# Residual stream with the tokens on the partitions: norm statistics from ScalarE's accumulated squares, y stationary in the output projection, normalised x turned by the DMA crossbar

**Trace summary.** The page is one execution under the profiler, slowest core; times in us unless marked ns, Lnnn a source line. Parts: engine busy times, 40 slices in busy tenths (PEclk is TensorE's granted clock), DMA queues, the critical chain, the costliest instruction groups (busy, mean ns, idle before and its releaser), DMA issues.

```text
span 527.5 us, 10110 instructions; the slowest of 8 cores (525.4 to 527.5 us)
## 1 busy us (share of the span) xinstructions
PE 492.0 (93%) x2832; PEld 277.0 (53%) x2832; DVE 322.7 (61%) x480; ACT 293.9 (56%) x535; POOL 166.0 (31%) x250
## 2 busy tenths in 40 slices
PE   1569999899999999999999999999999999999972
PEld 0225555455555555555555555555555555555562
DVE  0353656833686657665756766586557667664565
ACT  3362345464755665657475656647564755654563
POOL 3311211201631631244145127313512451253080
PEclk9798999999999999999999999999999999999998
DMA  7999992000000000006957403100100110011024
GB/s 214 184 178 221 180 258 79 2 0 2 1 1 1 2 2 0 2 0 96 160 106 121 80 2 56 28 1 30 62 31 0 67 67 0 2 72 59 1 108 153
DMA packets 10293, 34.66 MB, mean 66 GB/s; under 512 B 896, under 2 KB 4352, under 8 KB 8832
## 3 DMA queue, kind: packets, MB, share of 16 engines
q0 software_dynamic: 3728, 17.04, 19.5%
q1 hardware_dynamic: 6512, 16.98, 9.4%
HBM read 42.67 MB, written 8.39 MB: 97 GB/s over the span
## 4 chain that ended last, share of the span: by engine, by line
PE 88%; DMA 3%; issue 2%; DVE 2%; ACT 2%; POOL 1%; DVEq 0%; SPq 0%; ACTq 0%; POOLq 0%
PE bank L418 62%; PE bank L466 20%; PE bank L475 3%; PE bank L433 2%; DMA win<-w_in 2%; PE bank L452 1%; DMA x_sb<-xT 1%; POOL x_sb L735 1%; DVE ob L661 1%; DVE s L623 1%; DVE xs L577 0%; ACT L502 0%; ACT bl L557 0%; ACT L557 0%; ACT pn L502 0%
## 5 line engine op out<-in xcount | busy, mean ns | idle before, releaser
L418 PE MATMUL bank<-xs,win 128*128 128x416 bf16 (+2 forms) x1920 | 359.5, 341 | 9.3 <-DMA win<-w_in 5.3
L418 PEld LDWEIGHTS bank<-xs,win 128*128 128x128 bf16 x1920 | 189.1, 99 | 161.3 <-issue 16.9
L466 PE MATMUL bank<-y,wout 128*128 128x416 bf16 (+3 forms) x704 | 123.6, 321 | 1.5 <-POOL y L724 1.5
L735 POOL TENSOR_TENSOR x_sb<-x_sb,ob 128x832 f32<-128x832 f32 (+2 forms) x36 | 73.8, 2054 | 61.2 <-DVE ob L661 61.1
L466 PEld LDWEIGHTS bank<-y,wout 128*128 128x128 bf16 x704 | 67.7, 98 | 45.7 <-issue 1.8
L724 POOL TENSOR_TENSOR y<-c,sz 128x416 bf16<-128x416 f32 (+2 forms) x40 | 43.7, 1092 | 141.5 <-DVE c L606 92.1
L545 ACT ACTIVATE ob<-bank,par_sb 128x416 f32<-128x416 f32 (+3 forms) x88 | 50.0, 568 | 57.6 <-PE bank L466 54.2
L599 DVE SCALAR_TENSOR_TENSOR c<-ch,par_sb,c 128x416 f32<-128x416 f32 (+2 forms) x80 | 63.4, 792 | 15.8 <-ACT c L516 11.5
L577 DVE SCALAR_TENSOR_TENSOR xs<-x_sb,par_sb,pn 128x416 bf16<-128x416 f32 (+1 forms) x80 | 57.4, 756 | 25.1 <-ACT pn L505 24.7
L516 ACT ACTIVATE c<-ch,par_sb 128x416 f32<-128x416 f32 (+2 forms) x40 | 29.2, 730 | 71.2 <-DVE ch L590 71.2
L590 DVE TENSOR_TENSOR ch<-c,bank 128x416 f32<-128x416 f32 (+1 forms) x40 | 23.4, 586 | 67.6 <-PE bank L452 59.3
(11 more groups left out here) (33 smaller groups left out, 235.4 us busy)
## 6 DMA issues: line engine op xcount, KB each, us to landing
x_sb<-xT SPq DMA_DIRECT2D x10, 832.0 KB, 14.6
win<-w_in POOLq DMA_DIRECT2D x7, 1024.0 KB, 14.4
oT<-x_sb SPq DMA_DIRECT2D x16, 416.0 KB, 2.5
wout<-w_out POOLq DMA_DIRECT2D x4, 1024.0 KB, 30.9
win<-w_in POOLq DMA_DIRECT2D x7, 512.0 KB, 17.0
win<-w_in POOLq DMA_DIRECT2D x6, 256.0 KB, 11.7
oT<-x_sb SPq DMA_DIRECT2D x4, 384.0 KB, 2.4
wpool<-w_pool POOLq DMA_DIRECT2D x1, 256.0 KB, 16.0
```

The lines of the kernel that those rows point to most:

```text
L418: mm = e.matmul(b[:, f:W], lhsT=win_sb[j][:, q, k, :], rhs=xs_of(l, i)[:, k, f:], start=(k == 0), stop=(k == KC - 1))
L466: mm = e.matmul(bank[:, cols], lhsT=wout_sb[:, m, k, :], rhs=y_of(l, i)[:, k, cols], start=(k == order[0]), stop=(k == late))
L735: e.tensor_tensor(out=x_sb[:, i, m:m + r, cols], in0=x_sb[:, i, m:m + r, cols], in1=ob_sb[:, slot_of(n):slot_of(n) + r, cols], op=ALU.add) ...
```

**Starting point.**

| | before |
|---|---|
| median of 3 runs (lowest, highest) | 529.74 us (529.18, 530.51) |
| profiled execution, its own time | 529.07 us |
| its span, slowest core | 527.5 us (cores 525.4 to 527.5) |
| PE busy | 492.0 us, 93%, 2832 matmuls |
| DVE busy | 322.7 us, 61% |
| ACT busy | 293.9 us, 56% |
| POOL busy | 166.0 us, 31% |
| DMA | 34.66 MB, mean 66 GB/s |

**Computes.**

```python
def rmsnorm(x, g):
    inv = lax.rsqrt(jnp.mean(x * x, axis=-1, keepdims=True) + 1e-6)
    return x * inv * g

for l in range(2):                                  # DEPTH; D_MODEL = 1024
    proj = rmsnorm(x, pre_norm[l]) @ w_in[l]        # 1024 -> 3072
    b_a, c_a, h_a, z_a, u_b, z_b = split(proj, 6)   # 512 columns each
    y_a = b_a * causal_conv3(c_a * h_a, conv_w[l], conv_b[l]) * silu(z_a)
    y_b = multiscale_pool(u_b, w_pool[l], pool_scale[l]) * silu(z_b)   # windows 2, 4, 8, 16
    x = x + rmsnorm(concat(y_a, y_b) @ w_out[l], post_norm[l])
```

**Change tried.** x lies with the tokens on the partitions, in parts of 128 tokens (and one of 32, the halo) by 1024 channels; tiles are 416, 512, 384, 384 and 384 tokens wide. A sum of squares is one ScalarE activation with an accumulator (PQ, OM), GpSimd makes the reciprocal root of a column of 128 (PR, OR), and VectorE scales x into bf16 (XT), which a DMA transpose turns into the layout of the projections. The first two tiles of layer 0 are turned by TensorE instead (TR) and copied by ScalarE. In OM a slice of y is stationary and 512 columns of w_out stream. VectorE multiplies the bank by the gain (og) and adds to x (OX). Bank rotation goes from 6 to 8 banks; the gains are loaded as 128 equal rows; w_out of layer 1 is asked for after block 3 of layer 1's first tile, both halves together.

```diff
-W = 416
-NT = T // W
+SUB = 128
+WIDTHS = (416, 512, 384, 384, 384)
+NT = len(WIDTHS)
...
+def parts_of(i):
+    first = sum(WIDTHS[:i])
+    at = 0
+    out = []
+    while at < WIDTHS[i]:
+        if first + at < HALO:
+            out.append((0, HALO, None))
+            at = HALO
+        else:
+            out.append((at, SUB, (first + at - HALO) // SUB))
+            at += SUB
+    return out
...
+def by_pe(l, i):
+    return l == 0 and i < 2
...
+    def norm(l, p, i, at):
+        due.append([at, ("PQ", l, p, i)])
+        due.append([at + 1, ("PR", l, p, i)])
+        due.append([at + 2, ("XT", l, p, i)])
+        if by_pe(l, i):
+            due.append([at + 4, ("TR", l, p, i)])
...
-    NB, NOB, NSQ = 6, 12, 4
+    NB = 8
...
             @block.sync
+                    elif kind == "XT" and not by_pe(l, i):
+                        at, rows, _ = PARTS[i][p]
+                        e.wait_ge(xt_done, nXT[s])
+                        if l * NT + i >= 3:
+                            pl, pi = before(l, i, 3)
+                            e.wait_ge(group_done, nG[("BZ", pl, blocks_of(pl, pi)[-1], pi)])
+                        e.dma_start_transpose(out=xs_of(l, i)[:, :, at:at + rows],
+                                              in_=xt_sb[nXT[s] % 2][0:rows, :]).then_inc(turn_of(s)[0], 16)
...
             @block.tensor
+                    if kind == "TR":
+                        rows = PARTS[i][b][1]
+                        n = nXT[("XT", l, b, i)]
+                        e.wait_ge(xt_done, n)
+                        free_bank(s)
+                        for k in range(KC):
+                            mm = e.transpose(turn_bank(s)[:, k, 0:rows], xt_sb[n % 2][0:rows, 128 * k:128 * k + 128],
+                                             ident_sb[0:rows, 0:rows])
+                        mm.then_inc(group_done, 1)
+                    elif kind == "WM":
+                        for _ in range(32):
+                            e.matmul(banks[7][:, 0:128], lhsT=ones_sb[:], rhs=ones_sb[:], start=True, stop=True)
...
-                            mm = e.matmul(bank[:, cols], lhsT=wout_sb[:, m, k, :], rhs=y_of(l, i)[:, k, cols],
+                            mm = e.matmul(bank[0:rows, :], lhsT=y_of(l, i)[:, k, at:at + rows],
+                                          rhs=wout_sb[:, k, HALF * h:HALF * h + HALF],
                                           start=(k == order[0]), stop=(k == late))
                         mm.then_inc(group_done, 1)
-                    elif kind == "SM":
-                        n = nSM[s]
-                        m, cols = part_of(l, b, i)
-                        if m == 0 and n > KC:
-                            e.wait_ge(post_ln, n // KC)
-                        e.wait_ge(sq_done, n)
-                        e.matmul(post_bank[:, cols], lhsT=ones_sb[:], rhs=sq_sb[n % NSQ][:, cols], start=(m == 0),
-                                 stop=(m == KC - 1)).then_inc(sq_summed, 1)
...
             @block.scalar
+                        e.activation(out=squares_sb[0:rows, :], in_=x_of(b, i), func=AF.Square, scale=1.0 / 32,
+                                     accum_out=pre_sb[0:rows, nPQ[s] - 1, 0:1]).then_inc(pre_summed, 1)
+                    elif kind == "TR":
+                        at, rows, _ = PARTS[i][b]
+                        e.wait_ge(group_done, nG[s])
+                        e.activation(out=xs_of(l, i)[:, :, at:at + rows], in_=turn_bank(s)[:, :, 0:rows],
+                                     func=AF.Copy).then_inc(xs_copied, 1)
...
-                        e.activation(out=bl_sb[:, cols], in_=post_bank[:, cols], func=AF.Ln, scale=1.0 / D,
-                                     bias=pc(PC_EPS)).then_inc(post_ln, 1)
-                        e.wait_ge(post_ln, n)
-                        e.activation(out=bl_sb[:, cols], in_=bl_sb[:, cols], func=AF.Exp,
-                                     scale=-0.5).then_inc(post_rstd, 1)
+                        e.activation(out=squares_sb[0:rows, HALF * (b % 2):HALF * (b % 2) + HALF], in_=bank_of(s)[0:rows, :], func=AF.Square,
+                                     scale=1.0 / 32,
+                                     accum_out=post_sb[0:rows, at, b % 2:b % 2 + 1]).then_inc(om_summed, 1)
...
             @block.vector
+                        e.scalar_tensor_tensor(out=xt_sb[n % 2][0:rows, :], in0=x_of(b, i),
+                                               scalar=pre_sb[0:rows, q - 1, 2:3], op0=ALU.mult, in1=gpre_sb[0:rows, :],
+                                               op1=ALU.mult).then_inc(xt_done, 1)
...
+                    elif kind == "OM":
+                        n = nOR[("OR", l, b // 2, i)]
+                        rows, h = PARTS[i][b // 2][1], b % 2
+                        e.wait_ge(om_summed, nOM[s])
+                        e.wait_ge(d_gpost, 16 * (l + 1))
+                        if n > 2:
+                            e.wait_ge(x_added, x_added_by(results[n - 3]))
+                        e.tensor_tensor(out=og_sb[n % 2][0:rows, HALF * h:HALF * h + HALF], in0=bank_of(s)[0:rows, :],
+                                        in1=gpost_sb[0:rows, HALF * h:HALF * h + HALF],
+                                        op=ALU.mult).then_inc(og_done, 1)
                     elif kind == "OX":
+                        n = nOX[s]
+                        rows, r = PARTS[i][b][1], halves_of(l, b, i)
+                        e.wait_ge(post_rstd, n)
+                        e.wait_ge(og_done, 2 * n)
+                        for h in range(r):
+                            cols = slice(D // r * h, D // r * (h + 1))
+                            e.scalar_tensor_tensor(out=x_of(b, i)[:, cols], in0=og_sb[n % 2][0:rows, cols],
+                                                   scalar=post_sb[0:rows, n - 1, 4:5], op0=ALU.mult,
+                                                   in1=x_of(b, i)[:, cols], op1=ALU.add).then_inc(x_added, 1)
...
             @block.gpsimd
+                    if kind == "LQ":
+                        e.dma_start(out=win_sb[0][:, b, :, :], in_=w_in[0, 0, :, b, :, :]).then_inc(d_w0[b], 16)
...
                     elif kind == "LO":
                         if l > 0:
-                            e.wait_ge(group_done, nG[("OM", l - 1, 4 * b + 3, NT - 1)])
-                        e.dma_start(out=wout_sb[:, 4 * b:4 * b + 4, :, :],
-                                    in_=w_out[l, :, 4 * b:4 * b + 4, :, :]).then_inc(d_wout[b], 16)
+                            e.wait_ge(group_done, max(nG[t] for t in nOM if t[1] == l - 1))
+                        e.dma_start(out=wout_sb[:, :, HALF * b:HALF * b + HALF],
+                                    in_=w_out[l, :, :, HALF * b:HALF * b + HALF]).then_inc(d_wout[b], 16)
+                    elif kind == "PR":
+                        n = nPQ[("PQ", l, b, i)]
+                        st = pre_sb[0:PARTS[i][b][1], n - 1, :]
+                        rows = PARTS[i][b][1]
+                        e.wait_ge(pre_summed, n)
+                        e.tensor_scalar(out=st[:, 1:2], in0=st[:, 0:1], scalar1=1.0, scalar2=EPS, op0=ALU.mult,
+                                        op1=ALU.add).then_inc(pre_mean, 1)
+                        e.wait_ge(pre_mean, n)
+                        e.tensor_tensor(out=st[:, 2:3], in0=st[:, 1:2], in1=power_sb[0:rows, :],
+                                        op=ALU.pow).then_inc(pre_rstd, 1)
```

More of the change, by code:

```diff
@@ L27, with out_parts, halves_of @@
 UH = 16
-PC_PRE, PC_POST, PC_CW, PC_CB, PC_PS = 0, 8, 16, 28, 32
-PL = 36
+HALF = 512
+PC_CW, PC_CB, PC_PS = 0, 12, 16
+PL = 20
 PC_TAB = DEPTH * PL
-PC_EPS = PC_TAB + 64
-NPAR = PC_EPS + 1
+NPAR = PC_TAB + 64
 Q_C, Q_H, Q_Z, Q_B, Q_U, Q_ZB = range(6)
+def parts_of(i):
[10 more added lines that the diff above has]
+    return out
+PARTS = [parts_of(i) for i in range(NT)]
+def out_parts(l, i):
+    return [p for p in range(len(PARTS[i])) if l == 0 or PARTS[i][p][2] is not None]
+def by_pe(l, i):
+    return l == 0 and i < 2
 def blocks_of(l, i):
     return (1, 2, 3, 0) if (l, i) == (DEPTH - 1, NT - 1) else (0, 1, 2, 3)
[L44 to L57, removed]
+def halves_of(l, p, i):
+    return 2 if (l, i) == (DEPTH - 1, NT - 1) and p == len(PARTS[i]) - 1 else 1
 def plan_stages():
@@ L64, in plan_stages @@
     pooled = []
-    unsummed = []
-    finishing = []
+    due = []
     def put(*stages):
         order.extend(stages)
[L71 to L96, removed]
-        pooled.append(("BP", l, j, i))
[L98 to L104, removed]
@@ L133, in out_of, with group @@
[L133 to L140, removed]
[3 rows of a table removed]
-        4: [("XS", 0, k, 1) for k in range(KC)],
-    }
-    third = norm_of(0, 2)
+    def group(stage):
+        put(stage)
+        if stage[0] == "OM" and stage[2] % 2 == 1:
+            part = (stage[1], stage[2] // 2, stage[3])
+            due.append([2, ("OR",) + part])
+            due.append([3, ("OX",) + part])
+        for d in due:
+            d[0] -= 1
```

(172 more changed lines are left out.)

356 lines of the change are left out of this document (156 added, 200 removed), and 3 rows, old and new, of the table second.

**Estimate beforehand.** TensorE was taken as the bound where the change acts. From 529.7 us, -25 for sums, +2.5 for output projection, -3.5 for tail and +1 for waits, start 0 net, gave 504.7 us; predicted 504 us, range 496 to 514.

**Outcome.** New time over old: 1.0673, so slower.

The changed kernel takes 565.17 us (median of 4 runs, 563.85 to 567.83) where the kernel before takes 529.85 us (529.18 to 530.51): ratio 1.0673, 95% interval 1.0632 to 1.0714. It is slower by 35 us; 504 us was forecast.

What follows compares the result with a forecast made beforehand.

Steps and rivals of the forecast that it cites:

- TensorE is the bound: From 110 to 160 us TensorE is busy for all 50.00 us; matmuls taken out there shorten the kernel, 0.173 us each.
- The start: First two tiles: PE transposes add about 4 us, sums and table loads go, 0.5 MB gains load; 0 net, within 3.
- About 144 sums leave the saturated stretch: Pre-norm and post-norm sums over the partitions taken off TensorE where it is always busy, 0.173 us each: -25 us.
- the wider output projection: Output projection on TensorE goes from about 264,000 to 270,000 streamed columns, the halo streaming 512 for 32 tokens: +2.5 us.
- +1 us for late banks and the late w_out: VectorE may hold banks in bursts, and layer 1's w_out is asked for late: +1 us in all.
- The tail after TensorE's last matmul: At the kernel's end, 8.7 us now; square, three GpSimd operations, half-width add and store need about 5: -3.5 us.
- The strongest other way: Crossbar turns over 14 us each, three outlasting a tile of some 42 us; TensorE waits, 545 us; slower given 0.05.

**Why the prediction was wrong.**

**The main cause of the slower time.** GpSimd was held for 40.07 us, and once more for 8.28 us, between its two loads of w_out, because the change cut the room for its queue's descriptors from 8192 to 2048 bytes and at the same time cut each half of w_out into 1024 runs of 2 KB. The second load went out only 0.4 us after the first had landed (84.8 us), and the memset of two columns that stands behind it in GpSimd's order held VectorE and then TensorE, which waited 36.3 us. With w_out in whole rows (128 runs a load) and nothing else altered the kernel took 523.45 us instead of 565.17 (one run, the only one of four with no core held up by something else). On the kernel before, the small room alone took 528.7 us, the many runs alone 528.75 us, and both together 575.69 us. So it takes both.

- *TensorE is the bound, and whatever matmul is taken out comes off the end, "as long as the other engines keep up".* The first half holds: 18.8 us of TensorE's busy time went. The second half is the step that failed. I weighed only VectorE, by its busy time, and that came out lower than I had estimated (333.7 us, not 350 to 385). The engine that failed was GpSimd, busy for 31% of the span. Its busy share says nothing here: it stood with no work while a load waited to be put into the queue.
- *The start was put at 0 net, give or take 3 us.* It cost 47.9 us up to the first pooled map, the matmul with w_pool that follows a block's pooling (43.0 to 90.9 us). 37.8 us of it went with the hold: with w_out in whole rows the map starts at 53.1 us. The other 10.1 us is a loop that I had not priced: each part of 128 tokens went round ScalarE (square 1.05 us and the accumulator's read 0.19), GpSimd (0.19 and 0.56), VectorE (1.28), TensorE (1.01) and ScalarE again (copy 1.02), 5.9 us a part, because the plan put the next square behind this part's copy. With the next part's square ahead of it a part took 2.3 us, the map started at 40.8 us, and the time fell from 523.45 to 510.84 us. With both mended the start is thus 2.2 us shorter than before, inside the range given for it. I had counted the removed sums and table loads and the added bytes, durations all, and not the order.
- *About 144 sums leave the saturated stretch, -25 us; the wider output projection +2.5 us; +1 us for late banks and the late w_out.* That is -21.5 us together. From the first to the last pooled map the changed kernel gained 5.6 us only: TensorE's busy time there fell by 17.4 us (454.0 to 436.6), and its idle time rose from 1.5 to 13.3 us. The mis-sized term is the +1 us for waits. 5.0 us of the idle time lie between 150 and 180 us, where VectorE waited 10.56 us for the post-norm gains, which SyncE asks for behind a crossbar turn; 4.4 us lie between 350 and 380 us, around the second hold of GpSimd (8.28 us); the rest is small waits. A wait also costs more than its length. These are TensorE's matmuls ahead of the wait near 170 us and behind it:

```profile
165.64 2.76 PE L512 MATMUL bank<-xs,win 128*128 128x384 bf16 x16
172.54 0.56 PE L551 MATMUL bank<-pb,wpool 128*128 128x512 bf16 x1 [4.14 <-DVE pb L708]
172.90 4.30 PE L512 MATMUL bank<-xs,win 128*128 128x384 bf16 x16
```

  As many matmuls of the same shape took 2.76 us before it and 4.30 us after it, and the granted clock was 1.00 (the level of 2.4 GHz) from 160 to 170 us and 0.83 on average, between the two levels of 1.2 and 2.4 GHz, from 170 to 180. The mechanism was right, and so was the price of the matmuls. With w_out in whole rows, the start overlapped and the gains loaded earlier, the stretch takes 436.9 us on a core with no late turn, 431.4 us busy and 5.5 us idle. Its busy time is 22.6 us under that of before, for a forecast of 22.5 (which counts the tail's sums too); its waits are 4.0 us over those of before, for a forecast of 1.
- *The tail after TensorE's last matmul shrinks by 3.5 us.* It is 7.4 us, for 8.7 before and 5 estimated, so it gained 1.3 us. From the last pooled map to the end the kernel gained 6.2 us (29.0 to 22.8), but the other 4.9 us lie ahead of the last matmul and are not matmul time either: TensorE is busy there for 15.7 us before and 15.4 us after. They are waits. Before, TensorE stood there for 4.5 us, 3.0 us of it in front of sums of squares, for ScalarE, and 1.5 us for y. That the whole end gained more than 3.5 us is luck, as I had not looked at these waits.
- *The strongest other way, crossbar turns of over 14 us each, three of them outlasting a tile.* The kernel was slower, as this rival said, but not by this cause: a turn of 128 tokens by 1024 channels lands 3.1 us (median of 26) after its issue, and in the profiled run of the changed kernel none took over 10.7 us on any core. Single turns of over 14 us do come in the kernels with the hold mended (last section).

Summed up: forecast and measurement are 61 us apart (a gain of 25, a loss of 36.1 in the span). 47.9 us of this lie in the start and 13.2 us behind it, where 25 us of gain were forecast and 11.8 came. With the hold, the loop and the late gains mended the 25 us are there on a clean core (18.6 and 6.2), and it ends at 498.9 us; the kernel as a whole then takes 520.47 us, since in each of its four runs some cores were held up, and the best median is 510.84 us, with the gains left late. I priced what every instruction costs and left two lines of the diff unread for their price: the room of a queue, and the shape of a load's runs.

**What to carry to other kernels.**

A load issued from an engine that also computes is an instruction which can wait. Before the room for descriptors is cut to win SBUF, count the separate runs of every load that can be outstanding (partitions times runs per partition), and store weights so that each partition reads one run. Look for what stands behind the load in that engine's order: here a memset of two columns carried 36 us to TensorE.

When several engines pass a small part around, the price is the whole loop unless the plan puts the next part's first step ahead of this part's last. Put the load of a constant in its queue ahead of anything that waits for compute. And read an experiment core by core: here a change that brought clean cores from 502 to 509 us down to 498 to 501 made the kernel, which is timed by its slowest core, 9.6 us slower.

**What the runs showed of the hardware.**

- GpSimd's queue has a limit that depends on the room and on the runs together. At 2048 bytes a load of 1024 runs went out, and the next of its size only after it had landed (40.07, 8.28 and 46.24 us of standing in three places); in the kernel before with both causes, behind the loads of w_in, even the first of 1024 runs stood for 13.18 us. Loads of 128 runs stood for 3.52 us at most. At 8192 bytes neither stood. The profile shows nothing but "issue" in front of the load. The Trainium skill, "DMA: Bandwidth & Descriptors", the section that sets SWDGE, HWDGE and iDMA apart, says that GpSimd's software computes a pair of descriptors per operation and appends it to rings in a part of SBUF set aside for them. The four variants of the kernel before (either room, either number of runs) agree as far as they go: the room's size and the number of runs count, and bytes do not: the loads moved the same bytes in all four.
- A crossbar turn of 256 KB takes 3.1 us from issue to landing, where a plain store of 512 KB takes 2.6 us (part 6 of the profile's page). The Trainium skill, "Advanced Engine Details and Errata", section on the X-bar transpose, says that such transposes are as fast as regular DMAs on this chip. In these turns, one at a time and with the start-up in the figure, that isn't seen: 262,144 bytes in 3.1 us are 85 GB/s, and the store, from issue to landing, 202 GB/s.
- Beside the loads of layer 1's weights a turn can land much later. With w_out in whole rows one turn on one core took 38.7 us, VectorE waited 27.9 us for it, and this core ended at 550.2 us while the others ended at 516.8 to 521.6. With the gains loaded earlier as well, single turns took 24.2 and 27.7 us on two of eight cores, where the longest was 11.9 to 12.8 us on the others. With the gains left late, where the four runs took 510.64 to 514.41 us, the longest turn on any core of the profiled run was 12.4 us. What picks the core and the turn wasn't tried and stays open.
- ScalarE reads its accumulator in an instruction of its own, 0.19 us behind each square; 100 of them are 19.4 us of ScalarE, which is busy for 35% of the span.
